# Attention loop of a two-layer encoder: the next head's maxima spread over other steps, and the turn of the negated peaks one step later

## The diff under test

The 65 maxima of the next head had steps 6 to 30: three in each even step, two in each odd step below 22, three in every step from 22. Now they have steps 5 to 28: three in each even step, two in each odd step below 14, three in every step from 14. So the last of them moves from step 30 to step 28, and `ROW_STEP` from 31 to 29. TensorE's turn of the negated peaks moves from the last point of `ROW_STEP` to the first point of the step behind it, from (31, 3) to (30, 0). VectorE's part is split: it negates in `ROW_STEP`, and scales the turned row in the step behind.

```diff
-    PEAK_POINTS = [(step, point) for step in range(6, NU) for point in ((0, 1, 2) if step % 2 == 0 else (1, 3) if step < 22 else (1, 2, 3))]
+    PEAK_POINTS = [(step, point) for step in range(5, NU)
+                   for point in ((0, 1, 2) if step % 2 == 0 else (1, 3) if step < 14 else (1, 2, 3))]
     PEAK_POINTS = PEAK_POINTS[:NPK]
...
     ROW_STEP = PEAK_POINTS[-1][0] + 1
...
-                        if H + 1 < HEADS and (step, point) == (ROW_STEP, 3):
+                        if H + 1 < HEADS and (step, point) == (ROW_STEP + 1, 0):
                             peak_row(H + 1)
...
-            def peak_row(H):
+            def negate_peaks(H):
                 dve.wait_ge(peak_done, (H + 1) * NPK)
                 nc.vector.tensor_reduce(negpeak[:, 0:NT_S], peaks[:, 0:4 * NT_S].rearrange("p (t c) -> p t c", c=4),
                                         AX.X, ALU.max, negate=True).then_inc(neg_done, 1)
                 nc.vector.tensor_scalar(negpeak[:, NT_S:NT], peaks[:, 4 * NT_S:4 * NT_S + 2], -1.0, None, ALU.mult)\
                   .then_inc(neg_done, 1)
+
+            def peak_row(H):
                 dve.wait_ge(row_mm, H + 1)
...
+            negate_peaks(0)
             peak_row(0)
...
                         if step == ROW_STEP:
+                            negate_peaks(H + 1)
+                        if step == ROW_STEP + 1:
                             peak_row(H + 1)
```

## What the kernel has to compute

```python
def mla(q_lat, kv_lat, k_rope, q_norm_g, w_qb, kv_norm_g, w_kvb):
    ...
    def block(args):                      # 16 heads, q and k of 64 + 32 columns, v of 64
        qn_b, qp_b = args
        s = (jnp.einsum('bqhd,bkhd->bhqk', qn_b, k_nope)
             + jnp.einsum('bqhd,bkd->bhqk', qp_b, k_pe)).astype(jnp.float32)
        p = jax.nn.softmax(s, axis=-1).astype(v.dtype)
        return jnp.einsum('bhqk,bkhd->bqhd', p, v)
```

## Baseline

| what | value |
|---|---|
| time, median of 3 | 3677.97 us |
| profiled execution | 3676.08 us, span 3674.3 us |
| TensorE busy | 3398.7 us (92%) |
| VectorE busy | 2219.8 us (60%) |
| ScalarE busy | 1977.1 us (54%) |
| maxima's reductions on VectorE | 662.3 us, 1,024 of 684 ns |
| the loop's first and last matmul of scores | 2095.7 and 3438.5 us |
| granted TensorE clock in the stretches 2605 to 2690 us | 1.00 |
| one head: its first scores, its first matmul of maxima | 2605.84 us, 2618.43 us |
| no-maxima steps: start to start of the first exponentials | 2608.73, 2610.76 us |
| TensorE's matmul of maxima (512 columns) to its next instruction | 2621.77 to 2621.99 us |

### Profiler output for the unedited kernel

How to read it: one execution, slowest core, us unless ns; L and a number is a source line. 1 busy time by engine, 2 the same in 40 slices (tenths; PEclk the granted TensorE clock), 3 DMA queues, 4 the chain that set the end, 5 groups by cost and what they waited for, 6 DMA issues and landing times. The chain is left out here.

```text
span 3674.3 us, 66539 instructions
## 1 busy us (share of the span) xinstructions
PE 3398.7 (92%) x27254; PEld 2472.0 (67%) x27254; DVE 2219.8 (60%) x4121; ACT 1977.1 (54%) x3181; POOL 737.5 (20%) x439
## 2 busy tenths in 40 slices
PE   6999999988999899789976699999999999999899
PEld 3778888877888778668764355555555555555687
DVE  4544443236877655564434477777777777776444
ACT  4433333336776622344444477777777777777521
POOL 0000000010000000000015444444444444444200
PEclk7999999999999999899998799999999999999999
DMA  5453231237757244113335311111111112211233
GB/s 219 158 103 119 88 115 64 71 71 143 150 110 139 82 146 138 62 49 126 122 128 133 88 37 37 37 37 37 40 37 37 37 40 50 51 39 54 81 133 108
DMA packets 342551, 322.92 MB, mean 88 GB/s; under 512 B 212519, under 2 KB 292399, under 8 KB 334791
## 3 DMA queue, kind: packets, MB, share of 16 engines
q1 hardware_dynamic: 328256, 308.15, 30.5%
q10 hardware_dynamic: 13991, 10.52, 1.4%
HBM read 207.04 MB, written 118.18 MB: 89 GB/s over the span
## 5 line engine op out<-in xcount | busy, mean ns | idle before, releaser
L1892 PE MATMUL ml_scores<-ml_q,ml_k 97*128 97x512 f16 (+1 forms) x3168 | 795.3, 377 | 17.0 <-DMA ml_q<-ml_peak_rows 17.0
L2041 ACT ACTIVATE ml_p_hi<-ml_scores 128x1024 f16<-128x1024 f32 (+1 forms) x528 | 533.4, 1010 | 349.1 <-PE ml_scores L1892 330.2
L2093 DVE TENSOR_REDUCE ml_peaks<-ml_aux 128x1 f32<-128x512 f32 x1024 | 662.3, 684 | 80.4 <-PE ml_aux L1892 70.4
L1869 POOL TENSOR_TENSOR ml_p_lo<-ml_p_f,ml_p_hi 128x1024 f16<-128x1024 f32 x256 | 545.7, 2132 | 767.4 <-ACT ml_p_f L2042 767.4
L2042 ACT ACTIVATE ml_p_f<-ml_scores 128x1024 f32<-128x1024 f32 (+1 forms) x528 | 530.8, 1005 | 0.0
L2111 DVE TENSOR_TENSOR ml_p_lo<-ml_p_f,ml_p_hi 128x1024 f16<-128x1024 f32 (+1 forms) x272 | 343.4, 1263 | 233.3 <-ACT ml_p_f L2042 232.6
L1892 PEld LDWEIGHTS ml_scores<-ml_q,ml_k 97*128 97x128 f16 x3168 | 286.5, 98 | 282.0 <-DMA ml_q<-ml_peak_rows 11.0
L1892 PE MATMUL ml_aux<-ml_k,ml_q 96*128 96x512 f16 (+1 forms) x1056 | 401.3, 383 | 63.6 <-DMA ml_q<-q_turned 33.9
L647 DVE TENSOR_TENSOR pr_x_lo<-hT,pr_x_hi 128x512 fp32r<-128x512 f32 (+1 forms) x280 | 178.4, 638 | 355.8 <-ACT pr_x_hi L634 355.0
L1972 PE MATMUL ml_out_ps<-ml_v,ml_p_hi 128*128 128x65 f16 x4096 | 382.4, 193 | 2.7 <-DVE ml_mixed L2125 1.5
L1973 PE MATMUL ml_out_ps<-ml_v,ml_p_hi 128*128 128x64 f16 x4096 | 379.8, 191 | 0.0
(11 more groups left out here) (263 smaller groups left out, 6016.8 us busy)
## 6 DMA issues: line engine op xcount, KB each, us to landing
late_w<-in_ada_w SPq DMA_DIRECT2D x32, 512.0 KB, 3.9
pr_w_raw<-in_ev_w SPq DMA_DIRECT2D x6, 2048.0 KB, 8.6
o_raw<-mixT SPq DMA_DIRECT2D x18, 512.0 KB, 4.6
x<-o_x SPq DMA_DIRECT2D x18, 512.0 KB, 3.1
gate_rows<-gt_result SPq DMA_DIRECT2D x36, 256.0 KB, 2.8
v<-gt_heads SPq DMA_DIRECT2D x36, 256.0 KB, 2.0
ml_k<-k SPq DMA_DIRECT2D x16, 576.0 KB, 5.5
ml_v<-v SPq DMA_DIRECT2D x16, 576.0 KB, 5.5
```

What stands on the lines that cost most here:

```text
L1869: nc.gpsimd.tensor_tensor(p_lo[:, u % 3, 0:w], p_f[:, u % 2, 0:w], p_hi[:, u % 3, 0:w], ALU.subtract).then_inc(lo_pool, 1)
L1892: return nc.tensor.matmul(dst, lhsT, rhs, start=start, stop=stop)
L2041: nc.scalar.activation(p_hi[:, u % 3, 0:w], src[:, 0:w], ACT.Exp).then_inc(exp_done, 1)
L2093: nc.vector.reduce_max(peaks[:, 4 * t + c:4 * t + c + 1], src[:], AX.X).then_inc(peak_done, 1)
```

## On the chip

Slower: a run takes 0.55% more time than it did.

The changed kernel takes 3697.72 us, the median of four runs (3694.74 to 3701.99), and the kernel before 3677.55 us (3676.95 to 3679.38): a ratio of 1.0055, 95% interval 1.0037 to 1.0072. It is slower by 20.2 us; 3684 us with a range of 3669 to 3693 was predicted. The profiled execution took 3695.67 us, span 3693.9 us. Nearly all of the difference lies in the attention loop: the profiled spans are 19.6 us apart (3674.3 before), and from the loop's first exponentials (2097.2 us before, 2096.9 us after) to its last (3438.88 and 3457.22 us) it is 18.6 us more. TensorE's granted clock is not the cause: it is 1.00 from 2300 to 3440 us in both profiles, and 0.968 and 0.967 over the whole program.

The account below looks back on a forecast made before the run. TensorE was taken to set the loop's pace, with the change only trading waits. The terms -18.8 + 19.4 + 3.5 + 2 gave +6 us, so 3684 us was predicted, range 3669 to 3693.

Parts of the forecast that it names:

- Dense steps: Loop pairs with six maxima: each loses 0.43 us; seven instead of four a head add 19.4 us.
- The way to the other side: Dense pair's loss is only start-up at the rhythm change or absorbed by ScalarE's slack: 3659 us; chance of faster 0.15.
- The evacuation of step 19: Between dense pairs nothing catches up behind it: full 0.63 us delay instead of 0.4 us, 3.5 us added in all.
- The negated peaks: Head's end: turn half a score (0.65 us) later leaves 0.1 of 0.74 us wait a head; 9.6 us go.
- The row: Row brought by DMA starts more than a step earlier, so TensorE's 9.2 us of waits for it go.
- Step 5: First maxima of a head: not too early, loads ended by 2613 us, first maximum at about 2617 us; no cost.
- GpSimd's low part: Near the head's end, four steps without maxima in a row may cost a wait or two on it, 2 us.

## Review

### Why the prediction named the right cause and still came out 14 us too low

**The main cause of the measured outcome.** The change makes the steps with three maxima begin at step 14 instead of 22 and end two steps earlier, so seven odd steps of a head are dense (have three maxima) instead of four. A dense odd step costs 0.43 us beyond TensorE's work, and the one in which VectorE also evacuates costs 0.22 us more than it did: (3 x 0.43 + 0.22) x 15 heads = 22.7 us, and the kernel became 20.2 us slower. With the dense steps begun at 22 again and the first maxima and the later turn as changed the kernel took 3672.13 us, ratio 0.9994 to the kernel before, where the whole change has 1.0055.

Some words first. TensorE's extra matmuls of maxima fill two small banks in turn, and one VectorE reduction reads each. In the odd steps VectorE also makes the low part, what the rounding of the exponentials left over. At the end of a head VectorE negates the maxima found (the peaks), TensorE turns them into a row, and a DMA brings the row to the next head's queries. The times of steps below are intervals from the start of a step's first exponential to that of the next step, medians over the 15 heads. TensorE's work alone is 2.03 us and 0.22 us for each maximum in the interval; the interval behind an odd step has the first maximum of the next step in it, so a dense one has four.

The mechanism can be read in the changed kernel's timelines, here in one odd step. VectorE first (start us, us, engine, line, operation, and in brackets the idle time before and what ended it):

```profile
2673.66 1.23 DVE L2114 TENSOR_TENSOR ml_p_lo<-ml_p_f,ml_p_hi 128x1024 f16<-128x1024 f32 x1 [0.46 <-ACT ml_p_f L2043]
2674.80 1.88 DVE L2094 TENSOR_REDUCE ml_peaks<-ml_aux 128x1 f32<-128x512 f32 x3
```

TensorE in the same step, in the same columns:

```profile
2673.96 0.38 PE L1893 MATMUL ml_aux<-ml_k,ml_q 96*128 96x512 f16 x1
2674.41 0.28 PE L1978 MATMUL ml_out_ps<-ml_v,ml_p_lo 128*128 128x65 f16 x4
2674.54 0.38 PE L1893 MATMUL ml_aux<-ml_k,ml_q 96*128 96x512 f16 x1
2674.99 0.28 PE L1978 MATMUL ml_out_ps<-ml_v,ml_p_lo 128*128 128x65 f16 x4
2675.54 0.39 PE L1893 MATMUL ml_aux<-ml_k,ml_q 96*128 96x512 f16 x1 [0.26 <-DVE ml_peaks L2094]
```

TensorE fills the first bank at 2673.96 us, but VectorE stands in front of it with the low part, which could not start before ScalarE had finished its exponentials, and reads that bank only from 2674.80 us, for about 0.68 us. The third maximum of the step needs the same bank and starts at 2675.54 us. Where a step has only two maxima the second bank is filled and no third is asked for so soon, and nothing is lost (2.68 us with three maxima in the interval). With VectorE computing only half of the low part in the dense steps (the result is then no longer the reference's), the interval fell from 3.33 to 2.91 us and the kernel to 3648.39 us: the time that the low part stands before the read is what costs.

How each step of the prediction fared, per head and times 15:

- **Dense steps: right.** The step priced a pair with six maxima at 0.43 us over one with five, and three more such pairs at 19.4 us. Measured: intervals of 3.33 us instead of 2.68 + 0.22 = 2.90, 0.43 us each, 3 x 0.43 x 15 = 19.4 us. The way to the other side that it named, a loss only at the change of rhythm or one that ScalarE's slack absorbs, did not happen: every dense interval has the whole loss.
- **The evacuation of step 19: right.** The step said that among dense steps nothing catches up behind it, so its loss grows from 0.4 to 0.63 us. Measured: 3.08 us against 2.68 before, 3.95 against 3.33 after, 0.40 and 0.62 us, 3.3 us more in all.
- **The negated peaks: right in size, not in reasoning.** The step took 0.64 us off each head, counting the wait for them by itself. The interval with the turn lost 1.01 us before the change (3.04 - 2.03) and loses 0.37 after it (2.40 - 2.03): 0.64 us. With the turn moved half a score later alone, however, the kernel took 3677.36 us, ratio 1.0001: the whole saving came back as a longer wait for the row (9.2 to 18.7 us in total). It counts in the changed kernel, where the negation and the row also start more than a step earlier; that the size came out is in part luck.
- **The row: wrong, the first of two steps that failed.** The step took the 9.2 us that TensorE waited for the row's DMA as 9.2 us of time. The wait is gone, and the interval into the next head did not shrink: 2.12 us before, 2.24 after, less 0.10 in the interval behind it, so 0.02 us more instead of 0.61 less. Before the change ScalarE was nearly as late there as the row. Its two exponentials of step 32 take 2.03 us to the start of the next, so of the interval of 2.12 us only 0.09 us could go. Its timeline before the change (start us, us, engine, line, operation, and in brackets the idle time before and what ended it):

```profile
2604.58 1.02 ACT L2041 ACTIVATE ml_p_hi<-ml_scores 128x1024 f16<-128x1024 f32 x1 [1.10 <-PE ml_scores L1892]
2605.50 1.02 ACT L2042 ACTIVATE ml_p_f<-ml_scores 128x1024 f32<-128x1024 f32 x1
2606.70 0.60 ACT L2041 ACTIVATE ml_p_hi<-ml_scores 128x512 f16<-128x512 f32 x1 [0.19 <-PE ml_scores L1892]
```

In the changed kernel GpSimd is later still: its low part of step 31 takes 2.13 us, from 2611.44 us, and the exponential of step 0 waits for it. ScalarE and GpSimd at that place:

```profile
2611.45 1.02 ACT L2042 ACTIVATE ml_p_hi<-ml_scores 128x1024 f16<-128x1024 f32 x1
2612.37 1.02 ACT L2043 ACTIVATE ml_p_f<-ml_scores 128x1024 f32<-128x1024 f32 x1
2613.69 0.60 ACT L2042 ACTIVATE ml_p_hi<-ml_scores 128x512 f16<-128x512 f32 x1 [0.30 <-POOL ml_p_lo L1870]
2611.44 2.13 POOL L1870 TENSOR_TENSOR ml_p_lo<-ml_p_f,ml_p_hi 128x1024 f16<-128x1024 f32 x1 [2.29 <-ACT ml_p_f L2043]
```

TensorE has only one weighing (from 2611.25 us) and the short scores of step 0 to do, 1.4 us, and then stands before the same low part; this wait took the row's place:

```profile
2611.25 0.20 PE L1973 MATMUL ml_out_ps<-ml_v,ml_p_hi 128*128 128x65 f16 x1
...
2611.98 0.82 PE L1893 MATMUL ml_scores<-ml_q,ml_k 97*128 97x256 f16 x6
2612.63 0.20 PE L1973 MATMUL ml_out_ps<-ml_v,ml_p_hi 128*128 128x65 f16 x1
...
2613.63 0.29 PE L1978 MATMUL ml_out_ps<-ml_v,ml_p_lo 128*128 128x65 f16 x4 [0.59 <-POOL ml_p_lo L1870]
```

  No run took away the row's wait alone. But with the dense steps begun at 22 again TensorE still waited 4.8 us in all for the row, and the interval into the next head was 2.24 us as in the changed kernel, where it waits for none:

```profile
PE ml_scores L1893 <- DMA ml_q<-ml_peak_rows: 4.8, 15, 1.4
```

- **Step 5: wrong, the second that failed.** The step asked only whether the next head's queries and keys had arrived, and they had: TensorE's list of waits has none for a load. But step 5 is odd, and the first maxima meet the same low part. The changed kernel's timeline of VectorE:

```profile
2624.16 1.39 DVE L2114 TENSOR_TENSOR ml_p_lo<-ml_p_f,ml_p_hi 128x1024 f16<-128x1024 f32 x1 [2.09 <-ACT ml_p_f L2043]
2625.48 0.68 DVE L2091 TENSOR_REDUCE ml_peaks<-ml_aux 128x2 f32<-128x512 f32 x1
```

And of TensorE, whose third matmul of maxima (at 2626.21 us) needs the bank of the first:

```profile
2623.93 0.38 PE L1893 MATMUL ml_aux<-ml_k,ml_q 96*128 96x256 f16 x2
...
2626.21 0.39 PE L1893 MATMUL ml_aux<-ml_k,ml_q 96*128 96x512 f16 x1 [0.31 <-DVE ml_peaks L2091]
```

  The first bank is filled from 2623.93 us and read from 2625.48. In steps 0 to 4 the exponentials set the pace (2.0 to 2.3 us a step, where they also wait for low parts), so TensorE is early at step 5 against them: its first maximum comes 0.23 us before the low part starts, where in the dense step above it comes 0.30 us behind. The interval grew by 0.92 us for two maxima worth 0.44: 0.48 us lost, 7.2 us in all. With the maxima begun at step 6, where VectorE makes no low part, and the rest as changed the interval was 2.20 us again, as before the change, and the kernel took 3686.62 us, ratio 1.0029 instead of 1.0055.
- **GpSimd's low part: the step allowed 2 us for four steps without maxima in a row.** TensorE's listed wait for it rose from 4.6 to 14.1 us, but where the row was waited for before: the 0.02 us a head of the row's term has it in already, and nothing is to be added.

The sum with the measured terms, per head: 3 x 0.43 + 0.22 + 0.48 - 0.64 + 0.02 = 1.37 us, times 15 is 20.5 us, and 20.2 were measured. The predicted sum was 6 us; of the 14.5 us between the sums the row accounts for 9.5 (9.2 that did not go, 0.3 that came) and step 5 for 7.2, less the 2 us allowed for GpSimd and 0.2 of the evacuation.

The Trainium skill, in "Perfetto Trace Analysis" (Optimization Strategies), says that where the matmul engine is idle waiting for others, one should optimize the engines that block the critical path. This case agrees: the reductions' waits lay on that path and cost 0.43 us each, and the row's did not. TensorE's wait for it was removed whole and the interval stayed, because ScalarE and GpSimd were as late as the row. The Trainium skill's page "DMA: Bandwidth & Descriptors" (Rules for kernel authors) advises to issue a transfer early and wait for it late so that its fixed cost overlaps. The changed kernel does that with the row and its 9.2 us of wait are gone, but that interval gained nothing by it here.

### What to carry to other kernels

An engine's wait is worth its length only if no other engine is as late at that point: before counting it, follow the next instructions of the other engines (here 2.03 us of ScalarE against 1.4 us of TensorE's work, then GpSimd's 2.13 us) and ask who would be waited for next. Waits that lie on one chain, as negation, turn, DMA and first use here, are priced together; taking away the wait at one link moved its 0.64 us to the next. With two buffers, what counts is what the reader does between two reads: a third request behind a 1.2 us instruction of the reader cost 0.43 us each time, and work started where the reader runs late paid 0.48 us even though its data were there.

### What the runs showed of the hardware that was not expected

The listed idle time of TensorE understates what a wait cost here. A dense step without the evacuation has 0.26 us listed, while the interval shows 0.43 us lost; in the step with the evacuation 0.6 us are listed and 1.04 lost (3.95 - 2.91). In the odd step shown above the group of four weighings begins at 2674.99 us. Where nothing is waited for, the next matmul follows such a group 0.12 us after its start (2611.86 to 2611.98 us in the same trace), so it could have begun at 2675.11; it began at 2675.54, 0.43 us later. The listed 0.26 us starts only where the group's drawn duration of 0.28 us ends. GpSimd's low part takes 2.13 us, a little more than ScalarE's 2.03 us a step: in steps without maxima the exponentials of two steps take 4.26 us instead of 4.06 where they wait for it, as from step 1 to 3 in both kernels (2.03 + 2.23) and from step 31 to the next head in the changed one (2.02 + 2.24).
